# An encoder trunk: the short input's second transform inside its second gated half, and P laid out by partition

### What is the reference?

```python
def mixer_ab(h, w_in, sgu_gain, w_s, b_s, w_out):     # layer 0
    p = h @ w_in                                      # 1024 -> 1536
    u = gelu(p[..., :512]); v = gelu(p[..., 512:1024]); f = p[..., 1024:]
    v = rmsnorm(v.reshape(Bn, S, 4, 128), sgu_gain)
    s = einsum('hpq,bnqhd->bnphd', w_s, chunks_of_128(v)) + b_s
    a = u * s
    ff = fftn(f.reshape(Bn, S, 4, 128), axes=(1, 3), norm='ortho').real
    return concatenate([a, ff], -1) @ w_out

def trunk(x, ...):
    for l in range(2):
        h = rmsnorm(x, norm_mix[l])
        x = x + (mixer_ab(h, ...) if l == 0 else mixer_c(h, ...))
        x = x + conv_ffn(rmsnorm(x, norm_ffn[l]), ...)   # 1024 -> 2 x 2816 -> 1024, width-3 conv
    return rmsnorm(x, final_norm)

return trunk(x_prompt), trunk(x_sample)   # (8, 2048, 1024) and (1, 16384, 1024)
```

### What was edited?

The phase u2p is gone (the second gated half is phase 2 of the new list). Its 65 frequencies are spread over the eight units of p's second gated half, after the spatial product of each unit, with the four wf pieces in the first four units. In all gated halves the spatial product runs two units behind v and u (before: one), with a third buffer for VN and UU. The norm of p's second half moves from the start into the first gated half, and the load of its x to the end of the start. P in DRAM is laid out by partition, so that a block of rows is one contiguous piece in each partition; blocks are read alternately from both ends (the rows j and 128 - j are ready together), and the first two blocks are loaded before u3 begins. The sample's tables TB_s come in 10 loads of seven frequencies in place of 65 loads. The sample's x tiles are loaded earlier: for half 0 in the second up-projection of p's last FFN, for half 1 in the gated half. Some buffers have moved to make room.

```diff
-        out.append(Phase("ab", slab, "ab", 0, ab_tiles(), ("fin", "p", 1, (0, 2, 4), 1) if slab == "s" else None))
+        out.append(Phase("ab", slab, "ab", 0, ab_tiles(), ("fin", "p", 1, (0, 2, 4), 1) if slab == "s" else ("ab", "p", 1, (0, 2, 4), 1)))
         if slab == "p":
-            out.append(Phase("u2p", "p", "ab", 0))
             out.append(Phase("ab", "p", "ab", 1, ab_tiles()))
             out.append(Phase("u3", "p", "ab", 0, [("wf", g) for g in range(4)]))
...
-    TB_d = {"p": din("TB_p", [65, 32, 64], BF16), "s": din("TB_s", [65, 128, 144], BF16)}
+    TB_d = {"p": din("TB_p", [65, 32, 64], BF16), "s": din("TB_s", [10, 128, 1008], BF16)}
...
+    UU = [SCRF[:, 1024 + i * 512:1536 + i * 512] for i in range(2)] + [WBF[0][:, 2048:3072].bitcast(F32)]
     SQV = SCRF[:, 2048:2560]
     ST = SCRF[:, 2560:3072]
-    VN = [XNB[:, i * 512:(i + 1) * 512] for i in range(2)]
+    VN = [XNB[:, i * 512:(i + 1) * 512] for i in range(3)]
+    TBs = [XNB[:, i * 1024:i * 1024 + 1008] for i in range(2)]
     XH = WST[0][:, 0:1000].rearrange("p (c n) -> p c n", c=8)
     WFT = BR[:, 16 * WB:16 * WB + 4096]
-    WFO = [BR[:, i * 2048:(i + 1) * 2048] for i in range(4)]
+    WFO = [BR[:, 4 * WB + i * 2048:4 * WB + (i + 1) * 2048] for i in range(2)]
...
+        slot[414 + 5 + (j * 84) // 65] = ("p", j)
+
+    def block(slab, u):
+
+
+        n = -(-128 // RB[slab])
+        i = u // 2 if u % 2 == 0 else n - 1 - u // 2
+        r0, r1 = i * RB[slab], min(128, (i + 1) * RB[slab])
+        return r0, r1, max(min(r, 128 - r) for r in range(r0, r1))
+
+    def freqs(u):
+
+        return range(65 * u // 8, 65 * (u + 1) // 8)
...
-                eng.dma_start(out=Pd[slab][j:129 - j:128 - 2 * j].rearrange("r p k -> p r k"),
+                eng.dma_start(out=Pd[slab][:, j:129 - j:128 - 2 * j, :],
                               in_=po[:, 0:2 * w].rearrange("p (r k) -> p r k", r=2)).then_inc(
                     *p_out[j % n].tick((slab, j)))
             else:
-                eng.dma_start(out=Pd[slab][j], in_=po[:, 0:w]).then_inc(*p_out[j % n].tick((slab, j)))
+                eng.dma_start(out=Pd[slab][:, j, :], in_=po[:, 0:w]).then_inc(*p_out[j % n].tick((slab, j)))
...
+        def load_p(slab, u):
+
+            r0, r1, jm = block(slab, u)
+            n = 8 if slab == "p" else 3
+            for i in range(n):
+                q.wait_ge(p_out[i], (slab, jm - (jm - i) % n))
+            w = 16 * K1[slab]
+            eng.dma_start(out=PBLK[slab][u % 2][:, 0:(r1 - r0) * w].rearrange("p (r k) -> p r k", k=w),
+                          in_=Pd[slab][:, r0:r1, :]).then_inc(*pb_in[u % 2].tick((slab, u)))
...
-                    if i < 6:
-                        x_tile("p", i // 3, i % 3)
+                    if i < 3:
+                        x_tile("p", 0, i)
+                    if i in (11, 12, 13):
+                        x_tile("p", 1, i - 11)
                     if i == 6:
...
                 ng = len(chunk_groups(ph.slab, ph.half))
-                for vt in range(2):
-                    weights(ph.w0 + 2 * vt)
-                    for u in range(vt * ng, vt * ng + ng):
-                        t = norm_at(ph, u, 4)
-                        if t is not None:
-                            y_tile(pi, t)
+                weights(ph.w0)
+                if ph.slab == "s" and ph.half == 0:
+                    q.wait_ge(pe_done, ("end", pi - 1))
+                    load_p("s", 0)
+                    load_p("s", 1)
                 if pi == 1:
-                    q.wait_ge(pool_done, ("xn", 15))
-                    q.wait_ge(pe_done, ("u1", 15))
                     load_zp(0)
+                    weights(ph.w0 + 2)
                     for g_ in range(4):
                         q.wait_ge(pool_done, ("piece", 6 + g_))
                         eng.dma_start(out=WST[g_ % 2][:, 0:1024], in_=wfT_d[g_]).then_inc(
                             *stage_in[g_ % 2].tick(8 + g_))
-            elif ph.kind == "u2p":
-                for e_ in (act_done, dve_done, pool_done):
-                    q.wait_ge(e_, ("end", pi - 1))
-                load_zp(1)
-                for j in range(65 + 3):
-                    if j < 65 and j % 4 == 0 and j >= 4 and j // 4 + 1 < 17:
-                        load_zp(j // 4 + 1)
-                    if j in (20, 36, 52, 67):
-                        g_ = (20, 36, 52, 67).index(j)
-                        q.wait_ge(act_done, ("wf", g_))
-                        eng.dma_start(out=wd["wf"][g_], in_=WFO[g_]).then_inc(*wf_out[g_].tick(g_))
-                    if 0 <= j - 3 < 65:
-                        store_p("p", j - 3)
+                elif pi == 2:
+                    for g_ in range(4):
+                        q.wait_ge(pool_done, ("piece", 8 + g_))
+                    q.wait_ge(pe_done, ("end", pi - 1))
+                    load_zp(1)
+                    for j in range(65 + 3):
+                        if j < 65 and j % 4 == 0 and j >= 4 and j // 4 + 1 < 17:
+                            load_zp(j // 4 + 1)
+                        if j in (12, 20, 28, 36):
+                            g_ = (12, 20, 28, 36).index(j)
+                            q.wait_ge(act_done, ("wf", g_))
+                            eng.dma_start(out=wd["wf"][g_], in_=WFO[g_ % 2]).then_inc(*wf_out[g_].tick(g_))
+                        if 0 <= j - 3 < 65:
+                            store_p("p", j - 3)
+                        if j == 40:
+                            q.wait_ge(pe_done, ("wf", 3, 3))
+                            load_p("p", 0)
+                            load_p("p", 1)
+                    weights(ph.w0 + 2)
+                else:
+                    weights(ph.w0 + 2)
+                    for u in range(2 * ng):
+                        t = norm_at(ph, u, 4)
+                        if t is not None:
+                            y_tile(pi, t)
+                            if t:
+                                x_tile("s", 1, t - 1)
+                    if ph.half == 0:
...
             elif ph.kind == "u3":
                 slab = ph.slab
                 weights(ph.w0)
-                n = units(ph)
-                for i in range(8 if slab == "p" else 3):
-                    q.wait_ge(p_out[i], (slab, 64 - (64 - i) % (8 if slab == "p" else 3)))
-                q.wait_ge(pe_done, ("end", pi - 2))
-                for u in range(n):
-                    if u >= 2:
-                        q.wait_ge(pe_done, ("u3", slab, u - 2))
-                    r0 = u * RB[slab]
-                    r1 = min(128, r0 + RB[slab])
-                    w = 16 * K1[slab]
-                    eng.dma_start(out=PBLK[slab][u % 2][:, 0:(r1 - r0) * w].rearrange("p (r k) -> p r k", k=w),
-                                  in_=Pd[slab][r0:r1].rearrange("r p k -> p r k")).then_inc(
-                        *pb_in[u % 2].tick((slab, u)))
-                    if slab == "s" and 1 <= u < 4:
-                        x_tile("s", 1, u - 1)
-                    if slab == "s" and u == 4:
-                        q.wait_ge(pe_done, ("end", pi - 1))
-                        q.wait_ge(act_done, ("sq", pi - 2, 3))
-                        q.wait_ge(dve_done, ("ap", pi - 2, 3))
+                for u in range(2, units(ph)):
+                    q.wait_ge(pe_done, ("u3", slab, u - 2))
+                    load_p(slab, u)
+                    if slab == "s" and u == 3:
                         x_tile("s", 1, 3)
-                    if slab == "p" and u == 4:
+                    if slab == "p" and u == 6:
                         for i in range(4):
                             q.wait_ge(p_out[i], ("p", 64 if i == 0 else 56 + i))
                         load_xt(16)
                         load_xt(17)
...
+                    if ph.kind == "up" and ph.slab == "p" and ph.stage == "f1" and ph.half == 1 and u in (24, 36, 48):
+                        x_tile("s", 0, u // 12 - 2)
                     if ph.norm and ph.norm[0] == "ab" and ph.slab == "p":
...
+    def u2_evac(q, eng, copy, done, j):
+
+        b, n = plan.get(("bank", "u2", j), (0, 0))
+        q.wait_ge(pe_done, ("u2p", j))
+        if j >= 8:
+            q.wait_ge(p_out[j % 8], ("p", j - 8))
+        elif j < 4:
+            q.wait_ge(z_out[0], 14)
+            q.wait_ge(z_out[1], 15)
+        copy(out=POp[j % 8].rearrange("p (s c k) -> p c s k", s=2, c=8),
+             in_=bank(b).rearrange("p (c s k) -> p c s k", c=8, s=2)).then_inc(*done.tick(("free", b, n)))
+        done.name(("po", "p", j))
...
+                    if u >= 2:
+                        v = u - 2
...
+                root(1)
                 for u in range(2 * ng):
-                    if u + 1 < 2 * ng:
-                        root(u + 1)
+                    if u + 2 < 2 * ng:
+                        root(u + 2)
...
-                        spatial(u - 1)
+                    if u >= 2:
+                        spatial(u - 2)
                     norm_do(pi, u)
+                    if pi == 2:
```

(121 more changed lines are left out.)

83 lines of the change are left out of this document (16 added, 67 removed).

### What did one profiled run look like?

One profiled execution on the slowest core, in us unless ns is written; L12 is line 12 of the kernel. 1 busy time (PEld: TensorE's weight loads), 2 busy tenths in 40 slices (PEclk: granted clock), 3 DMA queues, 4 the chain that ended last, 5 costly groups with the idle time before them and its releaser, 6 DMA issues.

```text
span 3344.6 us, 64886 instructions; the slowest of 8 cores (3312.7 to 3344.6 us)
## 1 busy us (share of the span) xinstructions
PE 2953.1 (88%) x21664; PEld 1999.0 (60%) x21664; DVE 1911.0 (57%) x3733; ACT 1604.2 (48%) x2772; POOL 1068.9 (32%) x1383
## 2 busy tenths in 40 slices
PE   2558889899999989896898688999999999999995
PEld 0448555566665556564666586666666666666663
DVE  3423367558646567635662444884782667864952
ACT  3333467648635457735562442562561324654631
POOL 4402468646444248741220202230230000321320
PEclk9759999999999999998999898999999999999997
DMA  8374789955585569977887551222222122222423
GB/s 254 115 198 127 221 265 281 304 169 166 174 264 193 169 198 292 282 216 173 221 249 219 118 161 40 81 79 74 76 84 76 52 92 67 76 82 70 107 83 60
DMA packets 246183, 520.78 MB, mean 156 GB/s; under 512 B 32208, under 2 KB 122576, under 8 KB 245856
## 3 DMA queue, kind: packets, MB, share of 16 engines
q1 hardware_dynamic: 245856, 516.63, 51.8%
HBM read 394.92 MB, written 121.63 MB: 154 GB/s over the span
## 4 chain that ended last, share of the span: by engine, by line
PE 63%; DMA 17%; POOL 5%; issue 5%; DVE 4%; ACT 3%; SPq 2%; POOLq 0%; DVEq 0%; ACTq 0%
PE PS L1450 25%; PE PS L1427 22%; PE PS L1474 8%; DMA WST<-up_w 7%; PE PS L1395 4%; PE PS L1242 2%; DMA TBB<-TB_s 2%; POOL WBF L1114 2%; DMA Z_p<-ZOB 1%; DMA XTB<-xtok_s 1%; DMA P_s<-ZOB 1%; DMA WST<-dn_w 1%; DVE SCRF L1079 1%; PE PS L1258 1%; DVE XR L925 1%
## 5 line engine op out<-in xcount | busy, mean ns | idle before, releaser
L1450 PE MATMUL PS<-HR,WBF 128*128 128x344 bf16 (+3 forms) x8448 | 1274.6, 311 | 38.5 <-DVE SCRF L1050 38.3
L1050 DVE SCALAR_TENSOR_TENSOR SCRF<-PS,fcw_t,SCRF 128x342 f32<-128x342 f32 (+3 forms) x2112 | 1076.1, 568 | 341.2 <-ACT SCRF L798 338.2
L1450 PEld LDWEIGHTS PS<-HR,WBF 128*128 128x128 bf16 x8448 | 818.2, 98 | 480.0 <-issue 58.2
L1427 PE MATMUL PS<-BR,WBF 128*128 128x342 bf16 (+3 forms) x5568 | 838.0, 311 | 16.8 <-POOL BR L1212 8.8
L798 ACT ACTIVATE SCRF<-PS,fcb_t,fcw_t 128x342 f32<-128x342 f32 (+3 forms) x1056 | 614.2, 634 | 468.0 <-PE PS L1450 371.5
L1212 POOL TENSOR_TENSOR BR<-SCRF 128x341 bf16<-128x341 f32 (+2 forms) x528 | 438.5, 836 | 1244.0 <-ACT SCRF L783 1209.2
L1427 PEld LDWEIGHTS PS<-BR,WBF 128*128 128x128 bf16 x5568 | 545.7, 98 | 296.8 <-issue 20.2
L1025 DVE TENSOR_TENSOR XR<-PS,XR 128x342 f32<-128x342 f32 (+3 forms) x384 | 190.9, 511 | 580.5 <-PE PS L1427 580.5
L1474 PE MATMUL PS<-HR,WBF 128*128 128x343 bf16 (+4 forms) x2304 | 341.7, 308 | 6.8 <-DVE BR L1085 6.7
L1474 PEld LDWEIGHTS PS<-HR,WBF 128*128 128x128 bf16 x2304 | 222.5, 97 | 125.0 <-issue 11.7
L645 ACT ACTIVATE XNB<-XTB 128x1024 bf16<-128x1024 f32 x144 | 152.2, 1057 | 287.6 <-PE PS L1258 156.7
(11 more groups left out here) (79 smaller groups left out, 1893.6 us busy)
## 6 DMA issues: line engine op xcount, KB each, us to landing
WBF<-wd_up SPq DMA_DIRECT2D x132, 512.0 KB, 3.5
XTB<-xtok_s SPq DMA_DIRECT2D x128, 512.0 KB, 5.7
WST<-up_w SPq DMA_DIRECT2D x88, 512.0 KB, 6.7
WBF<-wd_dn SPq DMA_DIRECT2D x48, 704.0 KB, 4.3
Z_s<-ZOB SPq DMA_DIRECT2D x128, 256.0 KB, 5.6
XTB<-Z_s SPq DMA_DIRECT2D x63, 512.0 KB, 4.1
wd_up<-WBF SPq DMA_DIRECT2D x44, 512.0 KB, 7.8
WST<-dn_w SPq DMA_DIRECT2D x32, 704.0 KB, 8.1
```

The lines of the kernel that those rows point to most:

```text
L1050: eng.scalar_tensor_tensor(out=dst[:, 0:n_], in0=PS[:, b * 512 + tap:b * 512 + tap + n_], scalar=fw[:, tap, j:j + 1], in1=dst[:, 0:n_], op ...
L1427: m = eng.matmul(bank(b, t1 - t0), lhsT=wb[:, c * 128:(c + 1) * 128], rhs=src[:, c, t0 - o0:t1 - o0], start=(c == 0), stop=(c == nk - 1))
L1450: m = eng.matmul(bank(b, hn), lhsT=wb[:, hf * 1024 + c * 128:hf * 1024 + (c + 1) * 128], rhs=H[:, c, t0 - 1 - hb:t1 + 1 - hb], start=(c == ...
```

### How fast was the old version?

| | us |
| --- | --- |
| time, median of 3 runs | 3348.3 |
| time of the profiled execution | 3346.47 |
| its span, slowest core | 3344.6 |
| PE busy | 2953.1 (88%) |
| VectorE, ScalarE, GpSimd busy | 1911.0, 1604.2, 1068.9 |
| norm apply (L925), one instruction, eight to a tile | 0.607 |
| PE busy in 66:124, end of the start | 25.76 of 58 |
| DMA packets, all; under 512 B | 246183; 32208 |

### What was predicted before the run?

Where the change acts, the prediction took loads, queue and stores, not TensorE, to set the pace. Its terms (-32, -9, -14, +6, -16, -12) summed to -77 us, some expected lost to bursts: 3274 us, range 3236 to 3326.

### What happened to the run time?

Run time stayed within half a per cent, up by 0.28%.

The changed kernel takes 3362.6 us (median of 20 runs) against 3351.8 before (20 runs on the same chips): ratio 1.0028, 95% interval 1.0015 to 1.0041. Both medians also hold executions slowed by a lower clock; every ratio here leaves those out. It is a little slower, by some 9 us, where a gain to 3274 us was forecast.

What follows compares the result with a forecast made beforehand.

Steps and rivals of the forecast that it cites:

- The table and x loads around the last down-projection: Last down-projection of p: x tiles go out earlier than its 8.31 us wait, 65 table loads become ten; together -12 us.
- Transform and gated half merged: Second transform and gated half of p: merged stretch keeps the transfers' demand, 80 us for 78 + 34; -32 us.
- the first gated half: First gated half of p: takes the three norm tiles from the start, DVE being idle half its time; +6 us.
- The rival that the forecast named: Merged stretch: in-order engines couple transform and gated chain, 104 us; with held-up loads about 3315 us; within 2% 0.41.
- The start: Start of the kernel: loses three of six norm tiles where PE is 25.76 of 58 us busy; -14 us.
- The output product of p: Output product of the prompt, 68 us: first blocks already loaded, loads of 6 KB per partition for 512 bytes; about -9 us.
- The gated half and output product of s: Sample's output product, 93 us: part of the first P block's wait goes, weights and last x tile still late; -16 us.

### Why was the prediction wrong?

The forecast was 3274 us, 77 us of gain in five terms; the kernel became 0.28% slower. In the profiled executions the five terms came to 7.1 us of loss, and all other stages to 6.6 us more, for which no cause is shown. **The main cause of the slowdown is a wait that the change put into the single transfer queue:** in front of each of the sample's table loads the queue stands until the item before is done, and the P stores behind it, which free the three output buffers, leave late. With the table loads one item later and no such wait, the last up- and down-projection of the prompt took 15.3 us less (343.6 to 328.3), and the kernel 13 us less (ratio to before 0.9989 for 1.0028). That is more than the slowdown, and the rest of the missing 77 us is not in it: that kernel is only level with the one before. Why no large gain stood against the wait, term by term:

- **The table and x loads around the last down-projection, -12 forecast, +14.6 measured.** This is the largest miss, 26.6 us. The step that failed was to count the loads (65 to 10, x earlier) and not the wait that a shared buffer brings. Without that wait the term comes to -0.7 us: the down-projection gains 10.3 us, and the up-projection, in which the moved loads now run, still loses 9.6. The moved x tiles do gain: put back, they make the down-projection 15.6 us longer and the up-projection 6.1 shorter. The Trainium skill, on the page "DMA: Bandwidth & Descriptors", section "Anatomy of one DMA — SWDGE (gpsimd) path", says of DMA in general that a semaphore wait happens on the issuing sequencer before dispatch (the section follows a transfer issued from GpSimd, these are issued from SyncE). By that, a wait in front of one load holds all behind it, and the trace agrees, with no P store issued between 1640.57 and 1647.50 us.
- **Transform and gated half merged, -32, and the first gated half, +6; together -26, measured -4.6.** The forecast took the larger demand, the transfers (62 us), and allowed for 80 us. A unit is instead one round through the in-order engines, 10.1 to 12.1 us from v to v on core 4. The rival that the forecast named had such a coupling, at 13 us a unit, but through the evacuations' wait for old stores, and that wait came to 4 to 5 us in the whole stretch (cores 0 and 4); the coupling goes through the reduction, power, scaling and bias of the gated chain and the ring of PSUM banks. With half the frequencies of each unit between v and u the stretch took 163.7 us for 176.1. Of the 9 us that are then still missing no run shows the cause, but PE waits 10.0 us (mean of the cores) at the end of that stretch for the weights of the output product, which stand in the queue behind the last P store; before, it waited there for a P block, for 0.6 to 2.5 us.
- **The start, -14, measured -2.0.** The forecast took idle engines at its end for a sign that norm tiles pace it. The transfers pace it, and the x loads were only moved to that end, so taking three norm tiles away gave little. With 4.2 MB of x taken out of it, the first v came at 97.3 us in place of 106.2, and the front as a whole still ended at the same 344.3 us.
- **The output product of p, -9, measured -0.3.** This was a reading error: its window of 68 us began 6 us ahead of its first matmul. From there it took 62 us for 59.7 of PE, so nothing was to be had inside it. Its first block is early now, but in front of it PE waits for the wf weights instead (13.6 us on core 4), where it waited for the block before (1.9 us).
- **The gated half and output product of s, -16, measured -0.6.** The forecast said that the weights and the last x tile still come after the gated half, but not that the weights stand behind an x tile that itself waits for a y tile to land (the store of a result out of the buffer that the x tile needs). PE waited 20.6 us for them on core 0. With the x tiles behind the weights, and the table loads one item later, it was 6.2 us, the two stages took 143.0 us for 147.6 (152.8 with the later table loads alone), and the kernel was 0.28% faster than the one before.

Right was that the moved x tiles help the down-projection, and that the weights of the sample's output product still come late. The sum counted the waits that were removed and left out those that stood right behind them or that the change brought.

### What carries over to other kernels?

A wait that is removed is worth only its distance to the next one that ends at the same place: list, for the first instruction of a stage, every load and semaphore that it needs, and when each would be there. In a single in-order transfer queue, put a load at a point where its condition is already known to hold. If it isn't, everything behind it pays; here, with three output buffers, two late stores held the next evacuation back. When two chains are interleaved on in-order engines, look on each engine and in each ring of buffers for an instruction of one chain that stands between the late steps of the other. Here there was one, and the period was near the sum of the chain; half of the work placed earlier took 12.4 us out of eight units.

### What did the runs show of the hardware?

- Gathering small pieces did little: 37,617 fewer packets with the same bytes left the DMA engines' share at 51.2% for 51.8%, and a P block of 5.8 KB per partition landed in 3.9 and 4.8 us for 4.7 and 4.8 in pieces of 576 bytes (720 KB each, cores 0 and 4).
- Stores into 128 partitions 73 KB apart in DRAM landed no later than stores into two contiguous rows (5.6 and 5.4 us against 5.5 and 5.9).
- Matmuls in a stretch with many gaps were slower themselves. The same 16 matmuls of v took 2.8 to 3.6 us in the merged half, and 1.91 us in five of eight units of core 4 once half of the second transform stood between v and u. The granted clock of the merged half was 0.77, a mean over its two levels, 1.2 and 2.4 GHz.
- Weights issued 27 us earlier were there sooner although they landed more slowly: 13.5 us from issue to landing for 10.3, and PE's wait fell from 20.6 to 6.2 us (core 0).
